# Router logits, token rows and square sums moved into the layer's closing projection, and routing joined with the experts

### What does this kernel compute?

```python
def rms_norm(x, gain):
    y = x * rsqrt(mean(x * x, axis=-1) + 1e-6)
    return y * gain

# layer 0: h = h + concat(attention, rwkv) @ w_out
# layer 1: h = h + hcat[:, :1024] * sigmoid(hcat[:, 1024:]),  hcat = gelu(s5) @ w_glu
# each layer: h = h + moe(rms_norm(h, norm_ffn[layer]))

def moe(h, ...):                                # 32 experts in 4 groups of 8
    grp = argmax(softmax(h @ w_group + b_group))           # top-1 group
    le  = (h @ w_expert + b_expert)[grp]                   # 8 logits of that group
    top_p, top_i = top_k(softmax(le), 2)
    gates = p_grp * top_p / sum(top_p)
    y[token] += gate * (silu(x @ w1[e]) * (x @ w3[e])) @ w2[e]
```

### What was edited?

- The closing projection of each layer also makes, for each output tile as soon as it is added to `hT`, that tile's part of the router logits (by raw states, with the norm's gain folded into the router weights), its rows by token (transposes of `hT`), and, in three portions, the sums of squares. `norm_phase` ahead of the experts is gone.
- `route_phase` and `expert_phase` are one stage, `moe_phase`. It makes 1/rms from the sums, scales the rows by token on ScalarE, scales the logits, chooses, ranks, and enters the loop over experts. The gain is applied as an expert's rows are taken out of PSUM.
- The first two experts' weights, the router's weights and its constants are loaded at the beginning of the closing projection. In `glu_phase` they stand in the SyncE queue between the third and the fourth load of `w_glu`. The ring of `w_glu` has three places instead of two. The first three loads of `w_out` are issued in `rwkv_output_phase`.
- All 32 S5 pairs are made in `attention_phase`; `near` there has one buffer instead of two, and the two temporary tiles of a pair are one.

```diff
-MIX_PAIRS = range(0, 24)
-OUT_PAIRS = range(24, 32)
+MIX_PAIRS = range(0, 32)
...
-        near = ph.sb("near", [P, 2, N_TOK])
+        near = ph.sb("near", [P, N_TOK])
...
@@ rwkv_output_phase, SyncE @@
+                for j in range(3):
+                    load_out_weights(core, sp, out_ring, out_loaded, j)
...
+class Front:
+    def __init__(self, core, layer, ph):
+        self.core, self.nc, self.layer, self.which = core, core.nc, layer, 2 * layer + 1
+        n = N_GROUPS + N_EXPERTS
+        self.by_token = ph.sb("by_token", [P, N_TILES, SLOTS, P])
+        self.square_sums = ph.sb("square_sums", [P, 3, N_TILES])
+        self.logits_t = ph.sb("logits_t", [64 + n, N_TOK - SPLIT])
+        self.w = ph.sb("route_w", [P, SLOTS, n])
+        self.b = ph.sb("route_b", [P, n])
+        self.consts = ph.sb("consts", [P, 8 + N_EXPERTS + MAX_ROUNDS + N_TILES])
+        self.order = ph.sb("order", [P, P])
+        self.here = ph.sb("here", [P, CAP])
+        self.numbers = ph.sb("numbers", [P, N_TILES])
+        self.ring = ph.sb("ring", [P, 2, 3, FF_TILES * D])
+        self.loaded = [[ph.sem(f"w{j}_loaded{u}") for j in range(3)] for u in range(2)]
+        self.w_loaded, self.consts_loaded = ph.sem("w_loaded"), ph.sem("consts_loaded")
+    def begin(self, ph):
+        self.ps_logits = ph.ps("ps_logits", [P, 512])
+        self.ps_tok = [ph.ps(f"ps_tok{x}", [P, 4, P]) for x in range(2)]
+        self.ps_tail = ph.ps("ps_tail", [P, 4, P])
+        self.junk = ph.sb("junk", [P, 2, 4 * P])
+        self.n_squares = 0
+        names = ("cleared", "folded", "turned", "taken", "tail_turned", "tail_taken", "logits_made", "squared")
+        self.s = {n: ph.sem(f"front_{n}") for n in names}
+    def load_weights(self, sp, expert, u, j):
+        src = self.core.dram[("moe_w1", "moe_w3", "moe_w2")[j]][self.layer][bass.ds(expert, 1)]
+        src = src.rearrange("a (p s) n -> (a p) (s n)", p=P) if j < 2 else src.rearrange("a (j p) n -> (a p) j n", p=P)
+        dst = self.ring[:, u, j] if j < 2 else self.ring[:, u, j].rearrange("p (j n) -> p j n", j=FF_TILES)
+        sp.dma_start(dst, src).then_inc(self.loaded[u][j], 16)
+    def load(self, sp):
+        dram = self.core.dram
+        sp.dma_start(self.w[:], dram[f"route_w{self.layer}"]).then_inc(self.w_loaded, 16)
+        for dst, name in ((self.b, f"route_b{self.layer}"), (self.consts, "route_consts"), (self.order, "token_order"),
+                          (self.here, "places"), (self.numbers, "token_numbers")):
+            sp.dma_start(dst[:], dram[name]).then_inc(self.consts_loaded, 16)
+        for u, j in LOAD_ORDER:
+            self.load_weights(sp, u, u, j)
+    def clear(self, pool):
+        self.nc.gpsimd.memset(self.square_sums[:], 0.0).then_inc(self.s["cleared"], 1)
+    def fold(self, dve):
+        dve.wait_ge(self.w_loaded, 1 + 16)
+        gain = self.core.gains[:, self.which].unsqueeze(2).to_broadcast([P, SLOTS, N_GROUPS + N_EXPERTS])
+        self.nc.vector.tensor_tensor(self.w[:], self.w[:], gain, ALU.mult).then_inc(self.s["folded"], 1)
+    def tile(self, pe, j):
+        nc, hT, s = self.nc, self.core.hT, self.s
+        if j == 0:
+            pe.wait_ge(s["folded"], 1 + 1)
+        for h, (lo, hi) in enumerate(((0, SPLIT), (SPLIT, N_TOK))):
+            last = nc.tensor.matmul(self.ps_logits[64 * h:64 * h + N_GROUPS + N_EXPERTS, 0:hi - lo], self.w[:, j],
+                                    hT[:, j, lo:hi], start=(j == 0), stop=(j == SLOTS - 1))
+        if j == SLOTS - 1:
+            last.then_inc(s["logits_made"], 1)
+        if j >= 2:
+            pe.wait_ge(s["taken"], 1 + j - 1)
+        for t in range(4):
+            last = nc.tensor.transpose(self.ps_tok[j % 2][:, t, :], hT[:, j, P * t:P * (t + 1)], self.core.ident[:, :])
+        last.then_inc(s["turned"], 1)
+        if j == 4:
+            pe.wait_ge(s["tail_taken"], 1 + 1)
+        nc.tensor.transpose(self.ps_tail[0:TAIL, j % 4, :], hT[:, j, 4 * P:N_TOK], self.core.ident[:, :])\
+          .then_inc(s["tail_turned"], 1)
+    def take(self, act, j):
+        scalar, s, rows = self.nc.scalar, self.s, self.by_token
+        act.wait_ge(s["turned"], 1 + j + 1)
+        scalar.copy(rows[:, 0:4, j, :], self.ps_tok[j % 2][:]).then_inc(s["taken"], 1)
+        if j == SLOTS - 1:
+            act.wait_ge(s["logits_made"], 1 + 1)
+            for h, count in ((0, SPLIT), (1, N_TOK - SPLIT)):
+                part = slice(64 * h, 64 * h + N_GROUPS + N_EXPERTS)
+                scalar.copy(self.logits_t[part, 0:count], self.ps_logits[part, 0:count])
+        if j % 4 == 3:
+            act.wait_ge(s["tail_turned"], 1 + j + 1)
+            scalar.copy(rows[0:TAIL, 4, j - 3:j + 1, :], self.ps_tail[0:TAIL]).then_inc(s["tail_taken"], 1)
+        if j in (3, 6, 7):
+            part, first = {3: (0, 0), 6: (1, 4), 7: (2, 7)}[j]
+            if part == 0:
+                act.wait_ge(s["cleared"], 1 + 1)
+            act.wait_ge(s["taken"], 1 + j + 1)
+            for t in range(4):
+                self.square(act, P, t, first, j, part)
+            if part != 1:
+                act.wait_ge(s["tail_taken"], 1 + (j + 1) // 4)
+                self.square(act, TAIL, 4, j - 3, j, part)
+    def square(self, act, n, t, first, last, part):
+        m = self.n_squares
+        if m >= 2:
+            act.wait_ge(self.s["squared"], 1 + m - 1)
+        self.nc.scalar.activation(self.junk[0:n, m % 2, 0:P * (last + 1 - first)],
+                                  self.by_token[0:n, t, first:last + 1].rearrange("p k n -> p (k n)"),
+                                  ACT.Square, accum_out=self.square_sums[0:n, part, t:t + 1]).then_inc(self.s["squared"], 1)
+        self.n_squares = m + 1
+LOAD_ORDER = [(u, j) for j in range(3) for u in range(2)]
...
@@ moe_phase, VectorE @@
...
+                dve.wait_ge(s["counted"], 1 + 1)
+                v.tensor_copy(rounds[0:1, 0:1], n_needed[0:1, 0:1]).then_inc(s["rounds_made"], 1)
...
                     make_index(0, blocks * r + 1)
...
                     take_x(blocks * r + 1)
@@ moe_phase, SyncE, ScalarE, TensorE @@
+                sp.wait_ge(s["scaled"], 1 + N_TILES)
+                sp.dma_start(core.hn_rows[0:full * P].rearrange("(t p) n -> p t n", p=P),
+                             front.by_token[:, 0:full].rearrange("p t k n -> p t (k n)")).then_inc(rows_stored[0], 16)
...
+                for t, n in enumerate(sizes):
+                    token = front.by_token[0:n, t].rearrange("p k n -> p (k n)")
+                    nc.scalar.mul(token, token, rstd[0:n, t:t + 1]).then_inc(s["scaled"], 1)
...
+                nc.tensor.matmul(ps_count[:, 0:N_TILES * N_EXPERTS], core.ones[:, :], every, start=True, stop=True)
+                nc.tensor.matmul(ps_rank[:, 0:N_TILES * N_EXPERTS], front.order[:, :], every, start=True, stop=True)
+                for back in range(1, N_TILES):
+                    last = nc.tensor.matmul(ps_rank[:, back * N_EXPERTS:N_TILES * N_EXPERTS], core.ones[:, :],
+                                            every[:, 0:(N_TILES - back) * N_EXPERTS], start=False, stop=True, ...)
@@ output_projection_phase @@
             def _(sp):
-                pairs.load(sp)
-                for n in range(len(OUT_PAIRS)):
-                    pairs.store(sp, n)
-                pairs.finish(sp)
+                front.load(sp)
...
                     last.then_inc(multiplied, 1)
                     if j >= 1:
-                        pairs.sum_lags(pe, j - 1)
+                        pe.wait_ge(drained, 1 + j)
+                        front.tile(pe, j - 1)
@@ glu_phase @@
+                for j in range(3):
+                    load(j)
+                front.load(sp)
+                for j in range(3, n_tiles):
+                    load(j)
...
+                    last.then_inc(multiplied, 1)
+                    if u == 0 and i >= 1:
+                        pe.wait_ge(added, 1 + i)
+                        front.tile(pe, i - 1)
@@ build_program @@
-    with nc.sbuf_tensor("hn1", states, F32) as hn:
-        norm_phase(core, 1, hn)
-        moe(core, 0, hn)
+        output_projection_phase(core, mix, out_ring, out_loaded, front)
+    moe_phase(core, 0, front)
...
-        glu_phase(core, hn)
-    with nc.sbuf_tensor("hn3", states, F32) as hn:
-        norm_phase(core, 3, hn)
-        moe(core, 1, hn)
+        glu_phase(core, hn, front)
+    moe_phase(core, 1, front)
```

More of the change, by code:

```diff
@@ L192, in _ @@
                                                        op0=ALU.mult, op1=ALU.mult)
[L195 to L229, removed]
 def by_columns(ap):
@@ L1398 @@
 FAR = -1e30
[L1401 to L1426, removed]
@@ L1429, in route_phase @@
-def route_phase(core, layer, hn, rank, gates, places, rounds, load):
-    nc, dram = core.nc, core.dram
[L1433 to L1439, removed]
+SPLIT = 2 * P
+class Front:
[89 more added lines that the diff above has]
+        self.n_squares = m + 1
@@ L1440, in route_phase, with moe_phase @@
```

(136 more changed lines are left out.)

315 lines of the change are left out of this document (132 added, 183 removed).

### What did one profiled run look like?

The page is one execution under the profiler, slowest core; times in us unless marked ns, Lnnn a source line. Parts: engine busy times, 40 slices in busy tenths (PEclk is TensorE's granted clock), DMA queues, the critical chain, the costliest instruction groups (busy, mean ns, idle before and its releaser), DMA issues. The chain is left out here.

```text
span 2468.8 us, 40524 instructions
## 1 busy us (share of the span) xinstructions
PE 1894.9 (77%) x16412; PEld 1218.4 (49%) x16412; DVE 842.6 (34%) x1672; ACT 406.4 (16%) x911; POOL 195.8 (8%) x256
## 2 busy tenths in 40 slices
PE   4929997799996955887788882678965887888872
PEld 3617775499995843333333332567852333333321
DVE  5807773834442432111111115772131111111115
ACT  1104444522221111000000000431120000000000
POOL 0200000234430000000000002000000000000001
PEclk8969998599998966899989995898966999988985
DMA  2282431000001335999999982651245999999972
GB/s 105 72 222 90 130 121 53 0 11 4 4 4 45 126 123 207 374 423 423 423 423 422 421 363 79 237 214 60 76 165 213 375 422 422 420 423 423 423 308 95
DMA packets 122951, 552.05 MB, mean 224 GB/s; under 512 B 11072, under 2 KB 33728, under 8 KB 105664
## 3 DMA queue, kind: packets, MB, share of 16 engines
q1 hardware_dynamic: 107712, 495.34, 50.8%
q10 hardware_dynamic: 7776, 28.32, 3.0%
q0 software_dynamic: 7328, 26.48, 2.9%
HBM read 496.78 MB, written 52.53 MB: 223 GB/s over the span
## 5 line engine op out<-in xcount | busy, mean ns | idle before, releaser
L1814 PE MATMUL exp_ps_up<-moe_ring,exp_x 128*64 128x512 f32 x2048 | 506.7, 651 | 109.9 <-issue 106.1
L1814 PEld LDWEIGHTS exp_ps_up<-moe_ring,exp_x 128*64 128x64 f32 x2048 | 178.0, 149 | 411.0 <-issue 410.9
L1844 PE MATMUL exp_ps_y<-moe_ring,exp_hidden_t 128*64 128x512 f32 x1024 | 245.1, 634 | 51.1 <-DMA moe_ring<-in_moe_w 45.4
L1773 ACT ACT_TABLE_LOAD x32 | 41.1, 1283 | 992.6 <-PE exp_ps_up L1814 992.6
L1844 PEld LDWEIGHTS exp_ps_y<-moe_ring,exp_hidden_t 128*64 128x64 f32 x1024 | 89.0, 145 | 187.2 <-issue 187.2
L1692 DVE TENSOR_TENSOR exp_hidden<-exp_ps_up,exp_hidden 128x512 f32<-128x512 f32 x32 | 22.1, 692 | 296.8 <-PE exp_ps_up L1814 296.8
L225 PE MATMUL glu_acc<-hn,glu_ring 128*128 128x264 f32 x512 | 116.6, 392 | 8.2 <-DMA glu_ring<-in_w_glu 8.2
L1701 DVE COPY exp_y_rows<-exp_ps_y 128x512 f32<-128x512 f32 x64 | 41.2, 686 | 239.1 <-PE exp_ps_y L1844 239.1
L1745 POOL DMA_INDIRECT exp_x_rows<-token_rows,exp_index x34 | 32.2, 946 | 1113.7 <-DVE exp_index L1676 1113.7
L225 PEld LDWEIGHTS glu_acc<-hn,glu_ring 128*128 128x128 f32 x512 | 98.9, 193 | 25.7 <-issue 8.4
L478 PE MATMUL att_acc<-hn,att_ring 128*128 128x272 f32 (+1 forms) x448 | 106.8, 392 | 0.0
(11 more groups left out here) (406 smaller groups left out, 2949.9 us busy)
## 6 DMA issues: line engine op xcount, KB each, us to landing
moe_ring<-in_moe_w SPq DMA_DIRECT2D x192, 2048.0 KB, 20.0
expert_rows<-exp_y_rows ACTq DMA_DIRECT2D x32, 512.0 KB, 10.2
s_g_t<-s_g_rows SPq DMA_DIRECT2D x16, 512.0 KB, 6.5
s_f<-s_f_rows SPq DMA_DIRECT2D x16, 512.0 KB, 6.3
glu_ring<-in_w_glu SPq DMA_DIRECT2D x16, 512.0 KB, 3.6
att_ring<-in_w_rw ACTq DMA_DIRECT2D x14, 512.0 KB, 3.6
s_turns<-s_turn_rows SPq DMA_DIRECT2D x16, 396.0 KB, 6.3
s_f_rows<-att_f SPq DMA_DIRECT2D x24, 256.0 KB, 2.0
```

The lines of the kernel that those rows point to most:

```text
L1773: nc.scalar.activation(hidden[:, :], ps_1[0:2 * CAP, :], ACT.Silu).then_inc(s["silued"], 1)
L1814: last = nc.tensor.matmul(ps_up[j][mine, :], x[:, k, mine], ring[:, u, j, 512 * k:512 * (k + 1)], start=(k == 0), stop=(k == SLOTS - 1))
L1844: last = nc.tensor.matmul(ps_y[h][mine, :], hidden_t[:, f, mine], ring[:, u, 2, at:at + 512], start=(f == 0), stop=(f == FF_TILES - 1))
```

### What were the times without the change?

| what | value |
|---|---|
| time, median of 3 runs (lowest to highest) | 2467.55 us (2464.03 to 2470.17) |
| the profiled execution's own time | 2470.55 us |
| its span | 2468.8 us |
| mean granted TensorE clock | 0.865 |
| TensorE busy (matmul) | 1894.9 us, 77% |
| VectorE busy | 842.6 us, 34% |
| ScalarE busy | 406.4 us, 16% |
| HBM traffic over the span | 223 GB/s |

### What was predicted before the run?

Between projection and experts neither TensorE nor DMA was taken as full; in attention TensorE set the pace. Layer 0 gains 34 us, layer 1 13: 2467.5 - 34 - 13 = 2420 us, range 2402 to 2438.

### Did it help?

Run time went down by 2.2%.

| | before | after |
|---|---|---|
| time, median of 4 runs (lowest to highest) | 2467.58 us (2464.03 to 2470.17) | 2412.8 us (2410.07 to 2414.14) |
| ratio to before | | 0.9778, 95% interval 0.9761 to 0.9794 |
| span of the profiled execution | 2468.8 us | 2411.9 us |
| mean granted TensorE clock | 0.865 | 0.875 |

The account below looks back on a forecast made before the run.

Parts of the forecast that it names:

- The main cause of the gain: From a layer's last projection tile to its first expert product: neither TensorE nor DMA is full; shortening saves 42 and 37 us.
- the GLU stage: Layer 1's projection: 14 us of new TensorE work for 8 shares, plus a weight-load stall of about 10 us.
- the gaps, forecast at 90 and 85 us before and 48 after: Last projection tile to first expert product: 48 us in place of each, saving 42 in layer 0, 37 in layer 1.
- The tail of the last tile: After the projection's last tile: its logits, rows and squares take 7 of the 48 us.
- the way from the new stage's first instruction to the first expert product: Start of the experts' stage: scaling, choosing, storing and gathering take 32 of the 48 us.
- the stage boundary: Between the projection and the experts' stage: one barrier takes 9 of the 48 us.
- TensorE sets the pace: Attention: TensorE busy 39.6 of 40 us, VectorE 29.5; eight more pairs at 1.76 us and tighter waits cost 16 us.
- 14 us of new work for TensorE: Layer 1's projection: the 8 tile shares of logits and transposes, about 1.7 us each, replace no pair work there.
- a 10 us stall: Layer 1's projection: fourth GLU weight load queues behind 12.6 MB, 30 us, while three tiles last 3 x 7.1 us.
- the shares of the tiles: Closing projections: each tile's logits and transposes cost TensorE about 1.7 us.
- the rest of layer 0: Layer 0's projection: earlier weights save 8 of 12.9 us waiting; tile shares cost as much as the pair work replaced.

### Why the prediction came out right, and which of its steps were wrong

The predicted 2420 us stands against 2412.8 us measured, inside the range. But that owes something to luck: two of its steps were off by some 24 us each, in opposite directions, and they cancelled. With either of them alone the sum would have left the range of 2402 to 2438 us.

**The main cause of the gain, as forecast.** The work between a layer's last projection product and its first expert product stood in series on a nearly idle chip. That gap fell from 94.2 to 38.6 us in layer 0 and from 85.3 to 38.3 us in layer 1, 102.6 us together. With the two norm stages put back alone the kernel took 2456.75 us, 44.0 more, and the two gaps grew by 40.0 us; so the norm stages are some 40 of the 102.6 us. With only the first experts' weights loaded late again, ahead of the token rows in the same queue, it took 2441.94 us, 29.1 more; the gaps grew by 42.6 us and layer 1's projection, the GLU stage, shrank by 14.2. The early load is thus needed for the short gap (it keeps the token rows' store from waiting behind 12.6 MB), but it is no saving by itself, as the kernel before loaded these weights beside its logits and transposes. Where the rest comes from is read from the traces and was not run apart. In layer 1 the logits and transposes, 22.6 us before, are made tile by tile and leave a tail of 6.4 us. The 16.5 us between the ranks and the experts' first work, most of them spent until the store of the token rows had landed, became 3.6 us. In layer 0 about 10 us more went with the pairs that moved out.

**Mis-sized: the gaps, forecast at 90 and 85 us before and 48 after.** They gave 102.6 us where 79 were forecast. After the change they were 38.6 and 38.3 us. The tail of the last tile (7 forecast, 6.4 measured) and the way from the new stage's first instruction to the first expert product (32 forecast, 28.3) were near; the stage boundary was put at 9 us and took 3.6. Before the change, some 8 us passed between the last work of routing and the experts' first instruction, but in layer 1 all but 2.7 of them passed before the store of the token rows had landed. Layer 0's gap before was 94.2 us from the last projection product; the forecast counted it from the last pair product, 4.0 us later.

**Wrong: "TensorE sets the pace" in attention, so that eight more pairs cost 16 us.** They cost 40.1 us (232.7 to 272.8 us). With eight pairs fewer, the smaller buffers kept, attention took 232.6 us and the kernel 2373.6 us, so it was the pairs; at 24 pairs the smaller buffers cost nothing. Adding only TensorE's and ScalarE's part of eight pairs to that kernel cost attention 15.0 us, near the 14 to 16 that the forecast had summed. Adding only VectorE's part cost 21.6 us, which it had put at nothing, since VectorE was busy 29.5 of 40 us. (Each of the two is known to some 4 us.) The step took an average for the state of every tile. A tile's TensorE time swings with whether it carries half a projection tile of 3.8 us; VectorE's pair steps are spread evenly and stand in program order ahead of the normalise, the division of the attention weights by their sum, that TensorE needs next. With VectorE's part alone TensorE waited for the normalise ten times after the stage's first wait, 10.4 us in the short tiles and 5.6 us in tiles with a projection half. In one of the long ones VectorE had idled before it was late: it waited 3.2 us until TensorE had read f, one of the two tiles made for a pair, and so freed its buffer. Then it had two pair steps to do ahead of the normalise. So the two engines wait for each other in turn, and the average share of busy time hides it. How much each of the two ways costs was not run apart. Taking the pairs one tile earlier removed VectorE's wait for f on TensorE, but TensorE then waited 16.1 us for g, the pair's other tile, and the time stayed at 2413.03 us.

Part of the cost of VectorE's part is the clock: with it alone TensorE's waits for the normalise grew by 13.5 us, while attention grew by 21.6, and the granted clock over the window from 172 to 400 us was 0.91 instead of 0.96. The Trainium skill, "Perfetto Trace Analysis", § Matmul Optimizations, says that TensorE scales its power with use, so that matmuls should run back to back. The traces agree, with those numbers.

**Right in sum: the GLU stage.** Forecast were 14 us of new work for TensorE and a 10 us stall, 24 in all; measured were 23.0. The stall was 11.5 us and cost 2.7 more by the clock; the shares of the tiles were cheaper, 1.1 us each where 1.7 were forecast (14.41 us of products in every 15.53), and the eighth falls behind the stage's last product. With the weights loaded late the stall was gone and the stage took 125.4 us instead of 139.6. The fourth weight load was issued at 1659.0 us and landed 26.9 us later, behind six loads of 2 MB in its queue. The Trainium skill, "DMA: Bandwidth & Descriptors", § Queues, rings and completion order, says that a DMA engine takes descriptors in the order of their ring. The trace agrees: the load waited while the engines moved 410 GB/s of other data.

**Right: the rest of layer 0.** The stretch up to the projection's first product fell by 10.1 us; TensorE's wait ahead of that product, for the weights before, went from 12.9 to 4.0 us (a saving of 8 was forecast). The earlier load was not run apart. A tile's share there replaced pair work of the same size: 8.4 us from tile to tile, against 8.8 before. The experts' stages themselves kept their length (528.9 and 527.1 us in layer 0), so that what was won ahead of them came through to the end.

### What carries over to other kernels?

Work that stands between two stages and only needs tiles of the first can be made tile by tile within it; what it is worth is the gap on the engine that the next stage waits for, not the busy time of the work. When something must move to make room, price it on every engine in the single iterations of the place where it goes, with what stands behind it in that engine's program order: an engine that is three quarters busy on average was late here in 12 of 40 tiles after the first wait. And a prefetch placed in the queue of loads that are needed soon costs its whole transfer less what is already buffered, here 11.5 us, and a lower clock behind it (0.84 for 17 us, 2.7 us more).

### What did the runs show of the hardware?

Short waits can cost TensorE more than their length. In the changed kernel's attention, after two waits of 0.36 and 0.51 us, the same twelve small products took 1.80 us instead of 1.13, at a granted clock of 0.57 where it had been 1.00 up to then. After a further wait of 1.86 us the next projection half took 4.82 us instead of 3.83. The granted clock over the window from 172 to 400 us was 0.89, and 0.96 before. The timeline of TensorE, of the changed kernel:

```profile
309.32 1.13 PE L2352 MATMUL att_ps_g<-att_f,att_first 128*32 128x128 f32 x12
...
317.35 0.43 PE L423 MATMUL att_out<-att_turned,values 16*64 16x128 f32 x2 [0.36 <-ACT att_turned L540]
...
318.87 1.80 PE L2352 MATMUL att_ps_g<-att_f,att_first 128*32 128x128 f32 x12 [0.51 <-ACT att_g_t L2378]
...
323.98 4.82 PE L438 MATMUL att_acc<-hn,att_ring 128*128 128x272 f32 x16
```

It does not happen each time. In the kernel with VectorE's part alone, waits of 0.35 and 0.50 us at the like place were followed by the same twelve products in 1.13 us. And attention, the same program in the changed kernel and in the one that loads the first experts' weights late, took 272.8 us in one and 268.4 in the other, with 25.7 and 25.1 us of waits for the normalise: from 380 to 410 us the granted clock was 0.83 in the first and 1.00 in the second. What decides this is open.

A stage boundary had no fixed price either. In layer 1, from the last busy instruction of one stage to the first of the next it was 1.4 us between the projection and the norm of the kernel before, 2.5 us between its norm and routing, 8.2 us between its routing and the experts, where the store of the token rows had still to land, and 3.6 us after the GLU stage of the changed kernel.
